# Feed-forward stage of a hybrid decoder layer: another order for the group copy of up values, and other engines for the weight splits

## Chip, cores and metric

The kernel runs on the 8 cores of one Trainium2 chip. Its time is the device time of the slowest core, in microseconds; 468.66 us is the median of 3 runs before the change.

## The reference

A decoder layer on x (1 x 1024 x 1024, float32): a token mixer (gated linear attention and a linear recurrence), cross-attention to 256 memory tokens, then a convolutional feed-forward part, then a last RMSNorm. The change is in the feed-forward part only:

```
hf = RMSNorm(x)
gate, up = split(hf @ w_ffn_in)          # 1024 x 2816 each
gate = causal depthwise conv, width 3 (gate)
f = silu(gate) * up
x = x + f @ w_ffn_out                    # 2816 x 1024
return RMSNorm(x)
```

## The kernel before

Each core owns 128 of the 1024 tokens. Up to the cross-attention it does what its tokens need of the token mixer; the feed-forward part works on its own 128 tokens (130 for the gate, since the convolution looks back two). There is no exchange between cores.

All weights come through one stream of 512 KB slots in a fixed order (`ORDER`). SP issues the loads in that order into 15 raw buffers, and each waits until the slot that held the buffer before has been used or split. In the feed-forward stage iteration t of 22 asks for gate tile t, up tile 4 + t (in t = 0 up tiles 0 to 4) and, from t = 3, output tile t - 3. So output lags by `OUT_LAG` = 3 and up runs ahead by `UP_AHEAD` = 4.

Gate weights are used as they are. Up and output weights are split for the matmul into a rounded part `w_hi` and the rest `w_lo` = raw - `w_hi`, three matmuls each (`up_slot` L1050, `out_part` L1078). The five pairs of `w_hi` and `w_lo` buffers are used in turn by all splits in stream order, and a rounding waits until TensorE has used the slot that had the pair before. Who splits: GpSimd does all up tiles and output tiles 18 to 21 (`hi` L481, `lo` L486); ScalarE rounds output tiles 0 to 17 (`round_out`, L1119) and VectorE subtracts (`rest_out`, L1329). `hi_by` and `lo_by` say which, and the semaphore counts follow from them.

The order of work in iteration t, each engine going strictly down its list:

- TensorE: gate tile t (L613, waits until VectorE has read gate t - 2); `turn_up(t)` (L1066), which transposes one tile of `u_tok` and needs the group's copy; up tile 4 + t (L1050); output tile t - 3 (L1078). In t = 3 it also adds x to the output sum.
- ScalarE: every fourth iteration the group copy `keep_up` (L1284), which takes four finished up tiles from PSUM to `u_tok`; `conv` (L1294); SiLU (L1297); `round_out(t - 1)` (L1119); `f_hi` (L1304).
- VectorE: `gate` (L1679); two steps of the convolution (L1683, L1686); up times the norm (L1689); times SiLU (L1693), that is `f_new`; `rest_out(t - 1)` (L1329); `f_lo` (L1673).

In the loop of ScalarE, before:

```
if t % UP_GROUP == 0 and t <= OUT_BY_POOL:
    keep_up(t // UP_GROUP)
...
act.activation(conv[t % 2][:, :], conv[t % 2][:, :], ACT.Silu).then_inc(s_sl, 1)
if 0 < t <= OUT_BY_POOL:
    round_out(t - 1)
act.wait_ge(s_f, t + 1)
```

Of the kernel before, what the change touches and what calls it, by code (L numbers as in the profile page):

```python
# [52 lines left out]
FF_TILES = D_FF // P  # L53
OUT_LAG = 3

UP_GROUP = HALF // P
UP_AHEAD = UP_GROUP

OUT_BY_POOL = FF_TILES - UP_AHEAD

F32 = mybir.dt.float32
F32R = mybir.dt.float32r
# [8 lines left out]
ORDER = ([("xr", 0), ("xr", 1), ("xg", 0), ("xg", 1), ("xg", 2), ("xg", 3), ("xr", 2), ("og", 0), ("og", 1),  # L71
          ("xr", 3), ("og", 2), ("gk", 0), ("og", 3), ("q", 0), ("q", 1), ("k", 0), ("k", 1)]
         + [("xk", i) for i in range(4)] + [("v", i) for i in range(4)] + [("xk", 4), ("xk", 5)]
         + [("xt", i) for i in range(PRE)] + [("xk", i) for i in range(6, 8)] + [("mix", i) for i in range(8)]
         + [("xv", i) for i in range(4)] + [("xq", i) for i in range(8)] + [("xv", i) for i in range(4, 8)]
         + [("xo", i) for i in range(8)])
# [6 lines left out]
SLOT = {key: n for n, key in enumerate(ORDER)}  # L83
# [60 lines left out]
SPLIT_AT = {n: i for i, n in enumerate(SPLIT_SLOTS)}  # L144


def hi_by(n):
    return "act" if ORDER[n][0] == "out" and ORDER[n][1] < OUT_BY_POOL else "pool"


def lo_by(n):
    return "dve" if ORDER[n][0] == "out" and ORDER[n][1] < OUT_BY_POOL else "pool"


HI_COUNT = {n: sum(hi_by(m) == hi_by(n) for m in SPLIT_SLOTS if m <= n) for n in SPLIT_SLOTS}
LO_COUNT = {n: sum(lo_by(m) == lo_by(n) for m in SPLIT_SLOTS if m <= n) for n in SPLIT_SLOTS}


# [15 lines left out]
def build(nc, xT, xtok, xown, memT, wstream, params, w_gk, w_rg_a, w_rg_x, gain_rows, marks_in, y):  # L174
    ctx = ExitStack()
    with ctx:
# [128 lines left out]
        def col(name, i=0):  # L305
            return par[:, PARAMS[name] + i:PARAMS[name] + i + 1]
# [15 lines left out]
        def sem(name):  # L322
            return ctx.enter_context(nc.semaphore(name))
# [3 lines left out]
        def raw(n):  # L327
            return raw_bufs[RAW_OF[n][0]]

        def loaded(n):  # L330

            place, _, uses = RAW_OF[n]
            return s_raw[place], 16 * uses
# [52 lines left out]
        s_f, s_fhi, s_flo = sem("f_product"), sem("f_hi_done"), sem("f_ready")  # L386
# [82 lines left out]
        def _(pool):  # L469
# [14 lines left out]
            def lo(n):  # L484
                pool.wait_ge(s_hi[hi_by(n)], HI_COUNT[n])
                pool.tensor_tensor(w_lo[:, SPLIT_AT[n] % SPLIT, :], raw(n)[:, :],  # L486
                                   w_hi[:, SPLIT_AT[n] % SPLIT, :].bitcast(F32), ALU.subtract).then_inc(s_lo["pool"], 1)
# [82 lines left out]
            for n in SPLIT_SLOTS[2:]:  # L570
                if hi_by(n) == "pool":
                    hi(n)
                if n == SLOT["gk", 0]:

                    pool.wait_ge(s_hi["pool"], HI_COUNT[n])
                    pool.tensor_tensor(w_lo[:, SPLIT_AT[n] % SPLIT, :], raw(n)[:, :],
                                       w_hi[:, SPLIT_AT[n] % SPLIT, :].bitcast(F32), ALU.subtract).then_inc(s_gkw, 1)
                    pool.wait_ge(s_gkw, 1)
                    beside, rest = (w[:, SPLIT_AT[n] % SPLIT, :].rearrange("p (k n) -> p k n", k=KT)[:, :, GK_REST:GK_ROWS]
                                    for w in (w_hi, w_lo))  # L580
                    pool.tensor_scalar(beside, rest.bitcast(F32), 1.0, 1.0, ALU.mult,
                                       ALU.mult).then_inc(s_lo["pool"], 1)
                elif lo_by(n) == "pool":
                    lo(n)
                for stage in after.get(ORDER[n], ()):
                    stage()
# [518 lines left out]
        def _(act):  # L1105
# [3 lines left out]
                step.settle()  # L1109
                step(act.activation(table[:, :], eps[:, :], function))  # L1110

            def round_out(t):

                n = SLOT["out", t]
                i = SPLIT_AT[n]
                act.wait_ge(*loaded(n))

                act.wait_ge(*used(SPLIT_SLOTS[i - SPLIT]))
                act.activation(w_hi[:, i % SPLIT, :], raw(n)[:, :], ACT.Identity).then_inc(s_hi["act"], 1)  # L1119
# [157 lines left out]
            def keep_up(g):  # L1277

                act.wait_ge(s_uu, min((g + 1) * UP_GROUP, FF_TILES))
                if g >= 2:  # L1280

                    act.wait_ge(s_utt, (g - 1) * UP_GROUP)
                width = min(UP_GROUP, FF_TILES - g * UP_GROUP) * P
                act.activation(u_tok[g % 2][:, 0:width], ps[:, UP_BANK + g % 2, 0:width], ACT.Identity).then_inc(s_ute, 1)  # L1284

            for t in range(FF_TILES):
                if t % UP_GROUP == 0 and t <= OUT_BY_POOL:
                    keep_up(t // UP_GROUP)
                if t == OUT_BY_POOL + 1 and FF_TILES % UP_GROUP:

                    keep_up(FF_TILES // UP_GROUP)

                act.wait_ge(s_gue, t + 1)
                act.activation(conv[t % 2][:, :], gate[t % 2][:, HALO:], ACT.Identity,  # L1294
                               scale=col("conv_ffn_w", 3 * t + 2), bias=col("conv_ffn_b", t)).then_inc(s_cv0, 1)
                act.wait_ge(s_cv, t + 1)
                act.activation(conv[t % 2][:, :], conv[t % 2][:, :], ACT.Silu).then_inc(s_sl, 1)  # L1297
                if 0 < t <= OUT_BY_POOL:
                    round_out(t - 1)
                act.wait_ge(s_f, t + 1)  # L1300
                if t >= 4:

                    act.wait_ge(s_out, t - 3)
                act.activation(f_hi[t % 4][:, :], f_new[t % 2][:, :], ACT.Identity).then_inc(s_fhi, 1)  # L1304
# [16 lines left out]
        @block.vector  # L1321
        def _(dve):
            step = Steps(dve, s_dve)
            def rest_out(t):

                n = SLOT["out", t]
                i = SPLIT_AT[n]
                dve.wait_ge(s_hi["act"], HI_COUNT[n])
                dve.tensor_tensor(w_lo[:, i % SPLIT, :], raw(n)[:, :],  # L1329
                                  w_hi[:, i % SPLIT, :].bitcast(F32), ALU.subtract).then_inc(s_lo["dve"], 1)  # L1330
# [340 lines left out]
            def f_rest(t):  # L1671
                dve.wait_ge(s_fhi, t + 1)
                dve.tensor_tensor(f_lo[t % 4][:, :], f_new[t % 2][:, :], f_hi[t % 4][:, :].bitcast(F32),  # L1673
                                  ALU.subtract).then_inc(s_flo, 1)

            for t in range(FF_TILES):
                c, g, f = conv[t % 2], gate[t % 2], f_new[t % 2]
                dve.wait_ge(s_gu, t + 1)
                dve.tensor_tensor(g[:, :], ps[:, GATE_BANK + t % 2, 0:N], own_rstd[:, :], ALU.mult).then_inc(s_gue, 1)  # L1679

                dve.wait_ge(s_cv0, t + 1)
                dve.wait_ge(s_gue, t + 1)
                step(dve.scalar_tensor_tensor(c[:, :], g[:, 1:OWN + 1], col("conv_ffn_w", 3 * t + 1), c[:, :],  # L1683
                                              ALU.mult, ALU.add))
                step.settle()
                dve.scalar_tensor_tensor(c[:, :], g[:, 0:OWN], col("conv_ffn_w", 3 * t), c[:, :],  # L1686
                                         ALU.mult, ALU.add).then_inc(s_cv, 1)
                dve.wait_ge(s_utt, t + 1)
                dve.tensor_tensor(f[:, :], ps[:, UP_TURNED_BANK + t % 2, 0:OWN], own_rstd[:, HALO:],  # L1689
                                  ALU.mult).then_inc(s_ue, 1)  # L1690
                dve.wait_ge(s_ue, t + 1)
                dve.wait_ge(s_sl, t + 1)
                dve.tensor_tensor(f[:, :], f[:, :], c[:, :], ALU.mult).then_inc(s_f, 1)  # L1693
                if 0 < t <= OUT_BY_POOL:
                    rest_out(t - 1)
                dve.wait_ge(s_f, t + 1)
                f_rest(t)


            dve.wait_ge(s_gain, 16)  # L1700
# [93 lines left out]
```

## Time and profile before

| | |
|---|---|
| median of 3 runs | 468.66 us (468.55 to 469.28) |
| the profiled execution, span of its slowest core (7) | 474.0 us |
| the other cores in it | 459.2 to 471.5 us |
| busy on core 7: TensorE, VectorE, GpSimd, ScalarE | 412.9, 302.0, 268.7, 162.4 us |
| feed-forward stage on core 7, first `gate` of VectorE to the end of its last `f_lo` | 330.6 to 467.0 us |

No time of the profiled execution is given beside its span; the span is 1.1% above the median of the runs. Busy time is a sum over stages with different limits, so the stage is read by itself. In a timeline a row is one instruction (or a run of the same): its start and duration in us, engine, line, result and operands; in brackets the idle time of the engine before it and what ended that.

### The profile page before, as it was taken

What the parts mean: (1) busy time and instruction counts of PE and PEld (TensorE: products, weight loads), DVE (VectorE), ACT (ScalarE), POOL (GpSimd) and SP (SyncE); (2) the same over time, 40 slices, a digit from 0 to 9 for tenths busy, and PEclk for the clock granted to TensorE, in tenths of its full rate; (3) what the DMA queues carried; (4) which work ended last, traced back from release to release, by engine and by line L of the source; (5) the groups of instructions that cost most, each with busy time, mean ns of one, the idle gap of its engine ahead of it and who ended that gap; (6) DMA issues with size and microseconds to landing.
All of it is one profiled execution on the core that took longest, in us unless ns stands there. A gap on an engine that the chain in (4) does not pass through costs nothing.

```text
span 474.0 us, 6336 instructions; the slowest of 8 cores (459.2 to 474.0 us)
## 1 busy us (share of the span) xinstructions
PE 412.9 (87%) x2424; PEld 357.6 (75%) x2424; DVE 302.0 (64%) x451; ACT 162.4 (34%) x282; POOL 268.7 (57%) x173
## 2 busy tenths in 40 slices
PE   5999996399989809999999999999969969698964
PEld 4689885167658809999897987999957959587953
DVE  1986994999988998223243014224785867767884
ACT  3772024717294013322131204143233233324224
POOL 3996699461993931870019557803942837463660
PEclk9999999689979957999999988888876868779978
DMA  7974331006123730101799995067863957849001
GB/s 171 333 244 138 122 134 50 39 2 220 32 101 99 257 134 0 46 1 36 233 290 328 349 338 203 1 212 248 294 248 109 288 201 228 299 146 327 22 1 44
DMA packets 23069, 77.86 MB, mean 164 GB/s; under 512 B 3680, under 2 KB 4096, under 8 KB 22912
## 3 DMA queue, kind: packets, MB, share of 16 engines
q1 hardware_dynamic: 22176, 74.59, 47.6%
q10 hardware_dynamic: 864, 2.88, 2.0%
q8 instruction: 19, 0.31, 0.3%
q14 instruction: 10, 0.08, 0.1%
HBM read 76.94 MB, written 0.52 MB: 163 GB/s over the span
## 4 chain that ended last, share of the span: by engine, by line
PE 40%; DVE 35%; ACT 8%; issue 6%; POOL 5%; DMA 4%; SPq 1%; DVEq 0%; ACTq 0%; POOLq 0%
PE ps L613 11%; PE ps L811 4%; DVE f_lo L1673 4%; DVE lru_xc L1377 4%; DVE conv L1683 4%; PE ps L956 3%; PE ps L677 3%; DVE bsum L1482 3%; PE ps L1050 3%; DMA raw_gla<-wstream 3%; DVE conv L1686 3%; PE ps L621 3%; ACT w_hi L1119 2%; POOL w_lo L486 2%; ACT conv L1294 2%
## 5 line engine op out<-in xcount | busy, mean ns | idle before, releaser
L486 POOL TENSOR_TENSOR w_lo<-raw_own,w_hi 128x1024 fp32r<-128x1024 f32 x29 | 77.0, 2657 | 2.4
L481 POOL TENSOR_SCALAR w_hi<-raw_gla 128x1024 fp32r<-128x1024 f32 x20 | 24.1, 1203 | 86.1 <-DMA raw_gla<-wstream 39.8
L481 POOL TENSOR_SCALAR w_hi<-raw_own 128x1024 fp32r<-128x1024 f32 x30 | 39.6, 1319 | 52.4 <-PE ps L603 19.1
L486 POOL TENSOR_TENSOR w_lo<-raw_gla,w_hi 128x1024 fp32r<-128x1024 f32 x20 | 50.1, 2507 | 1.7
L613 PEld LDWEIGHTS ps<-ht,raw_h 128*128 128x128 f32 x208 | 29.4, 223 | 1.1 <-issue 0.4
L613 PE MATMUL ps<-ht,raw_h 128*128 128x130 f32 x208 | 29.6, 308 | 0.0
L1294 ACT ACTIVATE conv<-gate,par 128x128 f32<-128x128 f32 x22 | 10.9, 494 | 51.5 <-DVE gate L1679 51.5
L1683 DVE SCALAR_TENSOR_TENSOR conv<-gate,par,conv 128x128 f32<-128x128 f32 x22 | 18.2, 827 | 13.9 <-ACT conv L1294 13.9
L1050 PE MATMUL ps<-w_hi,ht_hi 128*128 128x512 f32 (+1 forms) x48 | 22.2, 463 | 0.0
L613 PE MATMUL ps<-h_own,raw_h 128*128 128x130 f32 x64 | 10.5, 341 | 13.4 <-ACT vT L1193 13.4
L1673 DVE TENSOR_TENSOR f_lo<-f_new,f_hi 128x128 fp32r<-128x128 f32 x22 | 20.8, 945 | 1.8 <-ACT f_hi L1304 1.8
L621 PE MATMUL ps<-a_hi,w_hi 128*128 128x512 f32 x64 | 20.5, 402 | 1.2 <-DVE lru_xr L1359 1.2
L562 POOL TENSOR_SCALAR lru_xc_hi<-lru_xc 128x512 fp32r<-128x512 f32 x8 | 5.9, 740 | 27.3 <-DVE lru_xc L1377 27.3
L1157 ACT ACTIVATE lru_ra<-ps,par 128x512 f32<-128x512 f32 x8 | 5.5, 688 | 45.7 <-PE ps L651 45.6
L1066 PE MATMUL ps<-ident,u_tok 128*128 128x128 f32 x22 | 7.2, 326 | 15.6 <-ACT u_tok L1284 15.6
L613 PEld LDWEIGHTS ps<-h_own,raw_h 128*128 128x128 f32 x64 | 10.3, 255 | 13.6 <-issue 13.6
L1050 PE MATMUL ps<-w_hi,ht_lo 128*128 128x512 f32 (+1 forms) x48 | 20.4, 426 | 0.0
L1050 PE MATMUL ps<-w_lo,ht_hi 128*128 128x512 f32 (+1 forms) x48 | 20.4, 424 | 0.0
L621 PE MATMUL ps<-a_lo,w_hi 128*128 128x512 f32 x64 | 20.2, 397 | 0.0
L621 PE MATMUL ps<-a_hi,w_lo 128*128 128x512 f32 x64 | 20.1, 396 | 0.0
L613 PEld LDWEIGHTS ps<-h_own,raw_own 128*128 128x128 f32 x160 | 19.0, 190 | 1.4 <-issue 1.0
L1078 PE MATMUL ps<-w_hi,f_hi 128*128 128x512 f32 x44 | 16.9, 467 | 3.2 <-DVE w_lo L1329 1.9
(291 smaller groups left out, 1228.5 us busy)
## 6 DMA issues: line engine op xcount, KB each, us to landing
raw_own<-wstream SPq DMA_DIRECT2D x54, 512.0 KB, 6.1
raw_gla<-wstream SPq DMA_DIRECT2D x39, 512.0 KB, 7.5
raw_h<-wstream SPq DMA_DIRECT2D x28, 512.0 KB, 6.5
x<-xT SPq DMA_DIRECT2D x7, 512.0 KB, 10.8
raw_own<-xtok SPq DMA_DIRECT2D x7, 512.0 KB, 4.0
raw_h<-wstream ACTq DMA_DIRECT2D x4, 512.0 KB, 7.2
mem_raw<-memT SPq DMA_DIRECT2D x1, 1024.0 KB, 5.8
raw_own<-wstream SPq DMA_DIRECT2D x2, 384.0 KB, 8.8
```

The lines of the kernel that those rows point to most:

```text
L481: pool.tensor_scalar(w_hi[:, i % SPLIT, :], raw(n)[:, :], 1.0, 1.0, ALU.mult, ALU.mult).then_inc(s_hi["pool"], 1)
L486: pool.tensor_tensor(w_lo[:, SPLIT_AT[n] % SPLIT, :], raw(n)[:, :], w_hi[:, SPLIT_AT[n] % SPLIT, :].bitcast(F32), ALU.subtract).then_inc(s ...
L613: mm = pe.matmul(out, w[:, k * P:(k + 1) * P], rhs(k), start=(i == 0), stop=(i == KT - 1))
L621: mm = pe.matmul(out[:, b, :], w[:, SPLIT_AT[n] % SPLIT, ws], h[:, k, b * HALF:(b + 1) * HALF], start=(k == 0 and m == 0), stop=(k == KT - ...
L677: mm = pe.matmul(main[n][:, b, :], w[:, n, ws], h[:, k, b * HALF:(b + 1) * HALF], start=(k == 0 and m == 0), stop=(k == KT - 1 and m == 2))
L811: mm = pe.matmul(out, w[:, SPLIT_AT[n] % SPLIT, k * P:(k + 1) * P], kt[:, c, :], start=(c == 0 and k % 2 == 0 and m == 0), stop=(c == PRE ...
L1050: mm = pe.matmul(ps[:, UP_BANK + g % 2, 0:width], h[:, k, :], w[:, SPLIT_AT[n] % SPLIT, r * width:(r + 1) * width], start=(k == 0 and p == ...
L1078: mm = pe.matmul(ps[:, OUT_BANK + b, :], f[t % 4][:, :], w[:, SPLIT_AT[n] % SPLIT, b * HALF:(b + 1) * HALF], start=(t == 0 and p == 0), st ...
L1294: act.activation(conv[t % 2][:, :], gate[t % 2][:, HALO:], ACT.Identity, scale=col("conv_ffn_w", 3 * t + 2), bias=col("conv_ffn_b", t)).th ...
L1377: ins = dve.scalar_tensor_tensor(b["xc"][:, back:], b["xr"][:, 0:S - back], tap[3 - back], b["xc"][:, back:], ALU.mult, ALU.add)
L1673: dve.tensor_tensor(f_lo[t % 4][:, :], f_new[t % 2][:, :], f_hi[t % 4][:, :].bitcast(F32), ALU.subtract).then_inc(s_flo, 1)
L1683: step(dve.scalar_tensor_tensor(c[:, :], g[:, 1:OWN + 1], col("conv_ffn_w", 3 * t + 1), c[:, :], ALU.mult, ALU.add))
```

## The change

Output weights are split by ScalarE and VectorE for all tiles, and so are up tiles 7 to 21 (`UP_BY_POOL` = 4 + 3); GpSimd keeps up tiles 0 to 6. In iteration t = 1 to 15 both engines first take up tile 6 + t; ScalarE does so ahead of `conv`, VectorE behind `gate`. Output tiles follow the list `OUT_TURN`: tile t - 1 in iterations 1 to 16, two tiles in 17 and 18, one in 19 and 20. ScalarE rounds them ahead of SiLU instead of behind it. The group copy of groups 1 to 4 moves from the start of t = 4, 8, 12, 16 to behind `conv` of t = 3, 7, 11, 15, that of the last group from t = 19 to t = 18, and that of group 0 to ahead of the loop. `f_lo` of tile t moves to the next iteration, behind `gate`.

```
--- before.py
+++ after.py
@@ -56,7 +56,9 @@
 UP_GROUP = HALF // P
 UP_AHEAD = UP_GROUP
 
-OUT_BY_POOL = FF_TILES - UP_AHEAD
+UP_BY_POOL = UP_AHEAD + OUT_LAG
+OUT_TURN = {i: [i - 1] for i in range(1, 17)}
+OUT_TURN.update({17: [16, 17], 18: [18, 19], 19: [20], 20: [21]})
 
 F32 = mybir.dt.float32
 F32R = mybir.dt.float32r
@@ -144,12 +146,17 @@
 SPLIT_AT = {n: i for i, n in enumerate(SPLIT_SLOTS)}
 
 
+def beside_ffn(n):
+    kind, i = ORDER[n]
+    return kind == "out" or kind == "up" and i >= UP_BY_POOL
+
+
 def hi_by(n):
-    return "act" if ORDER[n][0] == "out" and ORDER[n][1] < OUT_BY_POOL else "pool"
+    return "act" if beside_ffn(n) else "pool"
 
 
 def lo_by(n):
-    return "dve" if ORDER[n][0] == "out" and ORDER[n][1] < OUT_BY_POOL else "pool"
+    return "dve" if beside_ffn(n) else "pool"
 
 
 HI_COUNT = {n: sum(hi_by(m) == hi_by(n) for m in SPLIT_SLOTS if m <= n) for n in SPLIT_SLOTS}
@@ -1109,9 +1116,9 @@
                 step.settle()
                 step(act.activation(table[:, :], eps[:, :], function))
 
-            def round_out(t):
-
-                n = SLOT["out", t]
+            def round_weights(kind, t):
+
+                n = SLOT[kind, t]
                 i = SPLIT_AT[n]
                 act.wait_ge(*loaded(n))
 
@@ -1283,20 +1290,21 @@
                 width = min(UP_GROUP, FF_TILES - g * UP_GROUP) * P
                 act.activation(u_tok[g % 2][:, 0:width], ps[:, UP_BANK + g % 2, 0:width], ACT.Identity).then_inc(s_ute, 1)
 
+            keep_up(0)
             for t in range(FF_TILES):
-                if t % UP_GROUP == 0 and t <= OUT_BY_POOL:
-                    keep_up(t // UP_GROUP)
-                if t == OUT_BY_POOL + 1 and FF_TILES % UP_GROUP:
-
-                    keep_up(FF_TILES // UP_GROUP)
-
+                if t and UP_AHEAD + 2 + t < FF_TILES:
+                    round_weights("up", UP_AHEAD + 2 + t)
                 act.wait_ge(s_gue, t + 1)
                 act.activation(conv[t % 2][:, :], gate[t % 2][:, HALO:], ACT.Identity,
                                scale=col("conv_ffn_w", 3 * t + 2), bias=col("conv_ffn_b", t)).then_inc(s_cv0, 1)
+                if t % UP_GROUP == UP_GROUP - 1 and t < FF_TILES - UP_GROUP:
+                    keep_up(t // UP_GROUP + 1)
+                elif t == FF_TILES - UP_GROUP:
+                    keep_up(FF_TILES // UP_GROUP)
+                for i in OUT_TURN.get(t, ()):
+                    round_weights("out", i)
                 act.wait_ge(s_cv, t + 1)
                 act.activation(conv[t % 2][:, :], conv[t % 2][:, :], ACT.Silu).then_inc(s_sl, 1)
-                if 0 < t <= OUT_BY_POOL:
-                    round_out(t - 1)
                 act.wait_ge(s_f, t + 1)
                 if t >= 4:
 
@@ -1321,9 +1329,9 @@
         @block.vector
         def _(dve):
             step = Steps(dve, s_dve)
-            def rest_out(t):
-
-                n = SLOT["out", t]
+            def rest_weights(kind, t):
+
+                n = SLOT[kind, t]
                 i = SPLIT_AT[n]
                 dve.wait_ge(s_hi["act"], HI_COUNT[n])
                 dve.tensor_tensor(w_lo[:, i % SPLIT, :], raw(n)[:, :],
@@ -1677,6 +1685,10 @@
                 c, g, f = conv[t % 2], gate[t % 2], f_new[t % 2]
                 dve.wait_ge(s_gu, t + 1)
                 dve.tensor_tensor(g[:, :], ps[:, GATE_BANK + t % 2, 0:N], own_rstd[:, :], ALU.mult).then_inc(s_gue, 1)
+                if t:
+                    f_rest(t - 1)
+                if t and UP_AHEAD + 2 + t < FF_TILES:
+                    rest_weights("up", UP_AHEAD + 2 + t)
 
                 dve.wait_ge(s_cv0, t + 1)
                 dve.wait_ge(s_gue, t + 1)
@@ -1691,10 +1703,9 @@
                 dve.wait_ge(s_ue, t + 1)
                 dve.wait_ge(s_sl, t + 1)
                 dve.tensor_tensor(f[:, :], f[:, :], c[:, :], ALU.mult).then_inc(s_f, 1)
-                if 0 < t <= OUT_BY_POOL:
-                    rest_out(t - 1)
-                dve.wait_ge(s_f, t + 1)
-                f_rest(t)
+                for i in OUT_TURN.get(t, ()):
+                    rest_weights("out", i)
+            f_rest(FF_TILES - 1)
 
 
             dve.wait_ge(s_gain, 16)
```

## Rows read from the trace of the kernel before

**Rows 1.** Waits of core 7, 325 to 474 us: total, times, longest (us).
```profile
PE ps L1066 <- ACT u_tok L1284: 15.6, 5, 4.1
```

**Rows 2.** Windows of core 7 (columns in the first line).
```profile
core 7: us, PE busy (x) PEld busy (x) DVE busy (x) ACT busy (x) POOL busy (x), PEclk, DMA share, GB/s
...
255.00:270.00 15.00, 14.34 (x91) 12.43 (x91) 1.85 (x4) 3.12 (x5) 10.02 (x6) 1.00 1.01 344
...
300.00:315.00 15.00, 15.00 (x108) 14.73 (x107) 4.39 (x15) 3.97 (x12) 5.88 (x4) 0.81 0.27 76
...
384.00:411.40 27.40, 23.77 (x116) 20.85 (x116) 19.63 (x29) 8.51 (x17) 15.73 (x8) 0.76 0.66 227
```

**Rows 3.** Timeline of VectorE, core 7: start, duration, instruction, idle before.
```profile
356.93 0.28 DVE L1679 TENSOR_TENSOR gate<-ps,own_rstd 128x130 f32<-128x130 f32 x1
...
384.56 0.28 DVE L1679 TENSOR_TENSOR gate<-ps,own_rstd 128x130 f32<-128x130 f32 x1
...
391.52 0.29 DVE L1679 TENSOR_TENSOR gate<-ps,own_rstd 128x130 f32<-128x130 f32 x1 [1.95 <-PE ps L613]
...
402.60 2.46 DVE L1673 TENSOR_TENSOR f_lo<-f_new,f_hi 128x128 fp32r<-128x128 f32 x1
...
436.11 0.28 DVE L1679 TENSOR_TENSOR gate<-ps,own_rstd 128x130 f32<-128x130 f32 x1
...
436.96 0.35 DVE L1683 SCALAR_TENSOR_TENSOR conv<-gate,par,conv 128x128 f32<-128x128 f32 x1 [0.56 <-ACT conv L1294]
...
438.14 0.29 DVE L1693 TENSOR_TENSOR f_new<-f_new,conv 128x128 f32<-128x128 f32 x1 [0.25 <-ACT conv L1297]
...
439.02 1.22 DVE L1329 TENSOR_TENSOR w_lo<-raw_own,w_hi 128x1024 fp32r<-128x1024 f32 x1 [0.59 <-ACT w_hi L1119]
...
440.16 0.28 DVE L1673 TENSOR_TENSOR f_lo<-f_new,f_hi 128x128 fp32r<-128x128 f32 x1
...
440.44 0.29 DVE L1679 TENSOR_TENSOR gate<-ps,own_rstd 128x130 f32<-128x130 f32 x1
...
443.36 3.33 DVE L1329 TENSOR_TENSOR w_lo<-raw_h,w_hi 128x1024 fp32r<-128x1024 f32 x1
...
466.69 0.29 DVE L1673 TENSOR_TENSOR f_lo<-f_new,f_hi 128x128 fp32r<-128x128 f32 x1 [0.45 <-ACT f_hi L1304]
```

**Rows 4.** Timeline of GpSimd, core 7.
```profile
401.49 3.43 POOL L486 TENSOR_TENSOR w_lo<-raw_own,w_hi 128x1024 fp32r<-128x1024 f32 x1
```

**Rows 5.** Timeline of VectorE, core 4.
```profile
369.80 0.28 DVE L1679 TENSOR_TENSOR gate<-ps,own_rstd 128x130 f32<-128x130 f32 x1
...
397.29 0.28 DVE L1679 TENSOR_TENSOR gate<-ps,own_rstd 128x130 f32<-128x130 f32 x1
```

**Rows 6.** Timeline of TensorE, core 5.
```profile
403.08 0.27 PE L1066 MATMUL ps<-ident,u_tok 128*128 128x128 f32 x1
...
407.71 0.27 PE L1066 MATMUL ps<-ident,u_tok 128*128 128x128 f32 x1
```

**Rows 7.** Window of core 5 around them (columns as in rows 2).
```profile
401.00:406.00 5.00, 5.00 (x32) 4.43 (x32) 3.82 (x6) 0.78 (x3) 3.45 (x2) 1.00 0.36 98
```

**Rows 8.** Timeline of TensorE, core 7.
```profile
349.89 2.31 PE L613 MATMUL ps<-ht,raw_h 128*128 128x130 f32 x16
...
391.31 0.31 PE L1066 MATMUL ps<-ident,u_tok 128*128 128x128 f32 x1
...
396.74 0.31 PE L1066 MATMUL ps<-ident,u_tok 128*128 128x128 f32 x1
...
411.43 0.36 PE L1066 MATMUL ps<-ident,u_tok 128*128 128x128 f32 x1 [3.66 <-ACT u_tok L1284]
```

**Rows 9.** Timeline of ScalarE, core 7.
```profile
410.80 0.58 ACT L1284 ACTIVATE u_tok<-ps 128x512 f32<-128x512 f32 x1
...
437.95 1.04 ACT L1119 ACTIVATE w_hi<-raw_own 128x1024 fp32r<-128x1024 f32 x1
...
438.90 0.29 ACT L1304 ACTIVATE f_hi<-f_new 128x128 fp32r<-128x128 f32 x1
```

## The prediction

> **What bounds the kernel now.** I read four views of the feed-forward stage, the last third of core 7's span, and take these in order. First the waits: TensorE stood 15.6 us before `turn_up` in five stalls, each for ScalarE's group copy `u_tok` [rows 1]. That looks like a late copy, but a late copy can be a symptom. Second the windows: in a stretch of four iterations VectorE was busy 19.6 of 27.4 us, GpSimd 15.7, TensorE 23.8 at a mean granted clock of 0.76 [rows 2]. Third VectorE's own timeline, where `gate` (L1679) marks each iteration. `gate` 4 is at 356.93 and `gate` 8 at 384.56: 27.6 us for four iterations; the last `f_lo` ends at 466.98 [rows 3]. Only about once in four iterations VectorE waits for TensorE (1.95 us before the `gate` at 391.52); otherwise TensorE waits for it. The same small instruction takes 0.28 us in one place and 2.46 us in another, and the `f_lo` that took 2.46 us ended at 405.06, just after GpSimd's `w_lo` (401.49 for 3.43 us, to 404.92) [rows 3, 4]. VectorE is thus held up while GpSimd subtracts weights. Fourth, core 4: it goes from its `gate` 8 at 369.80 to `gate` 12 at 397.29 in 27.5 us, the same as core 7, though its clock was another: core 5, on the same die, shows TensorE's full iteration at 4.63 us (403.08 to 407.71) with a granted clock of 1.00 [rows 5 to 7], core 7 at 5.43 us (391.31 to 396.74) [rows 8] with 0.81. A block does not follow TensorE's clock, so TensorE is not its limit. The bound is the chain DVE to ACT to DVE of one iteration, stretched by GpSimd; the late copy comes from it, because the copy of a group stood behind `f_hi` of the iteration before.
>
> **The change, part by part.**
>
> *Splits moved.* GpSimd keeps up tiles 0 to 6. It loses 15 up and 4 output splits; ScalarE gains 19 roundings of 1.04 us [rows 9] and VectorE 19 subtractions of 1.22 us where GpSimd is quiet [rows 3]. Added work: 19.8 us ScalarE, 23.2 us VectorE. The duration is not settled by this alone: one such subtraction beside GpSimd took 3.33 us [rows 3], so 1.22 and 3.33 are the ends. I take 1.22, since after up 6 GpSimd has no more work. I now build VectorE's iteration, from its `gate` at 0, out of the undisturbed iteration from 436.11 to 440.44 (4.33 us, one subtraction in it, 1.14 us from its start to the next instruction) [rows 3]. `f_lo` of the tile before now runs at 0.28, in the gap where VectorE waited 0.56 us for ScalarE's first `conv`: no cost. The up subtraction runs from 0.48 to 1.62. `conv` then starts at 1.62 in place of 0.85. From `conv` to the product it is 438.14 - 436.96 = 1.18, so the product could start at 2.80. But ScalarE now rounds the output weights *ahead* of SiLU, and for that it waits until TensorE has used the up slot of this same iteration. What is queued behind that wait on ScalarE is SiLU, `f_hi` and the next up rounding, and VectorE's product waits for SiLU. TensorE's iteration is 396.74 - 391.31 = 5.43 us at the clock of core 7 [rows 8]; less the gate tile's 2.2 us, up and output slots are 1.6 us each, and the up slot ends about 1.7 us after `gate`. The rounding goes from 1.8 to 2.7 (0.95 us from its start to the next instruction, 437.95 to 438.90 [rows 9]), SiLU to 3.0, the product from 3.1 to 3.4, the output subtraction to 4.6. So VectorE needs 4.6 us per iteration, 0.9 less than TensorE: **TensorE becomes the bound**. ScalarE's next up rounding follows `f_hi` at about 3.8 to 4.8; VectorE wants it at 5.43 + 0.48. If that cover went, each late microsecond would be VectorE's.
>
> *Group copy moved.* It is issued after the first `conv` of t = 3, 7, 11, 15 and waits for the up slot that the output rounding waits for as well. It delays the rest of that iteration by about 0.5 us (0.58 us long [rows 9]), to 5.1 us, still under 5.43; and it is done 3 us before TensorE's next `turn_up`. Cost nothing, covered by TensorE's gate and output slots; the stall goes. With VectorE at 4.6 us it would mostly go even with the copy in its old place, so I put nearly all of the gain on the splits.
>
> *Loads.* No transfer is added, and SP's order stays. The raw buffers of up tiles are freed by VectorE about two iterations ahead of their use, and SP waits for the gate buffers before them anyway. Three loads of 512 KB per 5.43 us are 290 GB/s; the block now moves 227, and the queue has moved 344 at a full share [rows 2]. At that rate three loads take 4.6 us: under 5.43, so nothing, but a floor.
>
> *Start, t = 0 to 3.* TensorE already ran through these tiles and finished the matmuls of gate 4 at 349.89 + 2.31 = 352.2 [rows 8], while VectorE read them at 356.93. With VectorE at under 5 us an iteration it is there in time: 4.7 us won. Up 7 now comes by two engines after `f_hi` 0, around 338, before TensorE wants it.
>
> *Middle, t = 4 to 15.* 436.11 - 356.93 = 79.2 us now. After: 12 x 5.43 = 65.2. Won: 14.0. In it lie the stalls, 3.66 us in the one at 411.43 [rows 8], and the slower matmuls behind them that bring the mean clock of such a block to 0.76 [rows 2].
>
> *End, t = 16 to 21.* 466.98 - 436.11 = 30.9 now. After: t = 16 at TensorE's 5.43; t = 17 and 18 carry two output splits each, 2 x 0.95 on ScalarE before SiLU and 2 x 1.14 behind the product: 5.7, and 6.0 with the last group copy; t = 19 and 20 one split, 3.6 each; t = 21 as now 3.06. Sum 27.4. Won: 3.5. VectorE bounds here; TensorE's gate, turn and output slot are 3.9 us.
>
> Sum: 4.7 + 14.0 + 3.5 = 22.2 us. Against the profiled execution: its span of 474.0 becomes 451.8. That execution is 1.1% above the median of 468.66; the gain is in absolute time, from blocks whose length did not follow the clock, so I take it off the median: **446.5 us**.
>
> **A rule against it.** VectorE is the busiest engine of the bounding chain, and the change gives it 23 us more. The Trainium skill, page Perfetto Trace Analysis, section Optimizing Scalar/DVE Operations, says that when VectorE is saturated, work may be handed to ScalarE or even GpSimd; this is the reverse. It adds that these two share a read port, so that moves between them might not help. By the first half the stage would grow; that is the last rival below.
>
> **Rivals.**
> - *Higher clock.* If the slowest core is granted full clock through the stage, TensorE's iteration is 4.63 us [rows 6, 7], equal to the loads' 4.6: 14 iterations x 0.8 = 11 more, 435 us. Against: with TensorE busy throughout, core 7 was granted 0.81 at 300 to 315 [rows 2], and the change makes TensorE busier. 8%.
> - *ScalarE's order becomes the chain.* If nothing overlaps, an iteration is 4.33 + 1.14 + 0.95 (rounding ahead of SiLU) = 6.4 us: t = 4 to 15 wins 2, the ends 3: 464; between that and the forecast if some overlap remains. For: strict order on ScalarE, a wait for this iteration's up slot ahead of SiLU. Against: 0.9 us slack. 10%.
> - *Loads bound.* If they stay at 227 GB/s, an iteration takes 6.9 us and the middle wins nothing; what remains at the start and end is small: 467. Against: the 344. 3%.
> - *The change does less than it says:* stalls stay though GpSimd is quiet (15.6 us of the gain lost): 462. 2%.
> - *Slower.* VectorE's long instructions are not GpSimd's doing. Then its durations stay, and 23.2 us are added, of which only the idle time spent on TensorE (about 2 us per four iterations, 10 in all) takes some: 468.7 + 13 = 482. It decides as soon as VectorE needs over 79.2 / 12 = 6.6 us per iteration. Against: the end of `f_lo` with the end of GpSimd's subtraction, and undisturbed iterations as soon as GpSimd waits. 5%.
>
> The forecast itself has 72%. Its own bounds: 441 (the wait before output 0 and higher clock at the end, where core 7's matmuls already ran faster) to 452 (0.3 us slack lost per iteration). For eight in ten I reach toward both neighbours: 438 to 455. About 0.2%, 1 us, is what a measurement of this kernel can tell from no change: faster 0.93, within 0.01, slower 0.06.
>
> **What would show it.** `gate` of VectorE every 5.4 us from t = 4 to 17, each with a wait for TensorE of up to 0.9 us; `f_lo` at 0.28 us and subtractions at 1.22 throughout; no stall before `turn_up`; GpSimd empty after about 340; two long iterations, t = 17 and 18. Wrong if: `f_lo` or `conv` stay above 1 us with GpSimd idle; ScalarE's SiLU is late and `gate` waits for nothing; TensorE waits for a load; or the granted clock of the stage falls under 0.81.

## The result and the profile after

The changed kernel takes 429.48 us (median of 4 runs, 429.10 to 430.39), the kernel before 468.97 beside it; the ratio is 0.9165, 95% interval 0.9143 to 0.9186. That is 39.5 us less where 22.2 were forecast, and below the range. (Ratios here leave out executions in which one die ran slower than the other; where such executions lie in a median, the ratio is the number to read.)

Two of the changed kernel's cores, the one that ended last (0) and the one read below (3), with span and mean granted clock (the eight lie at 422.0 to 427.2 us and 0.940 to 0.958):

```profile
core 0: 427.2 us, clock 0.940
...
core 3: 422.3 us, clock 0.950
```

The feed-forward stage on core 3, in windows (the columns of [rows 2]):

```profile
core 3: us, PE busy (x) PEld busy (x) DVE busy (x) ACT busy (x) POOL busy (x), PEclk, DMA share, GB/s
345.00:370.00 25.00, 25.00 (x159) 22.38 (x158) 20.10 (x44) 16.90 (x31) 0.00 (x0) 1.00 0.99 325
370.00:395.00 25.00, 25.00 (x168) 22.72 (x167) 19.52 (x43) 15.15 (x28) 0.00 (x0) 1.00 1.01 331
```

TensorE is busy all the time at a granted clock of 1.00, GpSimd not at all, and the queue's share is 0.99 to 1.01 at 325 to 331 GB/s. [rows 2] had 23.8 of 27.4 us, 0.76, 15.7 us and 0.66 at 227 GB/s. VectorE's marks of the stage on the same core, `gate` 0, 4, 11, 16 and the last `f_lo` (line numbers have moved: `gate` is L1687 now, `f_lo` L1681):

```profile
316.40 0.29 DVE L1687 TENSOR_TENSOR gate<-ps,own_rstd 128x130 f32<-128x130 f32 x1
...
334.20 0.29 DVE L1687 TENSOR_TENSOR gate<-ps,own_rstd 128x130 f32<-128x130 f32 x1
...
366.10 0.29 DVE L1687 TENSOR_TENSOR gate<-ps,own_rstd 128x130 f32<-128x130 f32 x1 [0.32 <-PE ps L620]
...
389.43 0.28 DVE L1687 TENSOR_TENSOR gate<-ps,own_rstd 128x130 f32<-128x130 f32 x1
...
414.93 0.29 DVE L1681 TENSOR_TENSOR f_lo<-f_new,f_hi 128x128 fp32r<-128x128 f32 x1 [0.38 <-ACT f_hi L1312]
```

The middle, t = 4 to 15, is 55.2 us long, against 79.2 in [rows 3], and `gate` now waits for TensorE: about 0.3 us in 8 of the 12 iterations. TensorE's turns on core 0 are 4.66 us apart:

```profile
361.52 0.27 PE L1073 MATMUL ps<-ident,u_tok 128*128 128x128 f32 x1
...
366.18 0.27 PE L1073 MATMUL ps<-ident,u_tok 128*128 128x128 f32 x1
```

No wait for `u_tok` is left among TensorE's waits; these are all of core 0 from 318 us on:

```profile
PE ps L1085 <- DVE f_lo L1681: 2.2, 2, 1.3
...
PEld ps L1085 <- DVE w_lo L1337: 1.7, 1, 1.7
PEld ps L1085 <- issue: 1.3, 1, 1.3
```

One iteration on core 7 (t = 11, with a group copy), VectorE and ScalarE:

```profile
368.53 0.29 DVE L1687 TENSOR_TENSOR gate<-ps,own_rstd 128x130 f32<-128x130 f32 x1 [0.32 <-PE ps L620]
...
368.74 0.28 DVE L1681 TENSOR_TENSOR f_lo<-f_new,f_hi 128x128 fp32r<-128x128 f32 x1
368.86 0.50 ACT L1298 ACTIVATE conv<-gate,par 128x128 f32<-128x128 f32 x1 [0.49 <-DVE gate L1687]
...
368.94 1.22 DVE L1337 TENSOR_TENSOR w_lo<-raw_own,w_hi 128x1024 fp32r<-128x1024 f32 x1
...
370.02 0.60 ACT L1291 ACTIVATE u_tok<-ps 128x512 f32<-128x512 f32 x1 [0.67 <-PE ps L1057]
...
370.08 0.34 DVE L1695 SCALAR_TENSOR_TENSOR conv<-gate,par,conv 128x128 f32<-128x128 f32 x1
...
370.52 1.05 ACT L1126 ACTIVATE w_hi<-raw_own 128x1024 fp32r<-128x1024 f32 x1
...
371.47 0.30 ACT L1307 ACTIVATE conv<-conv 128x128 f32<-128x128 f32 x1
371.87 0.29 DVE L1705 TENSOR_TENSOR f_new<-f_new,conv 128x128 f32<-128x128 f32 x1 [0.86 <-ACT conv L1307]
372.08 1.22 DVE L1337 TENSOR_TENSOR w_lo<-raw_own,w_hi 128x1024 fp32r<-128x1024 f32 x1
372.19 0.31 ACT L1312 ACTIVATE f_hi<-f_new 128x128 fp32r<-128x128 f32 x1 [0.43 <-DVE f_new L1705]
372.41 1.04 ACT L1126 ACTIVATE w_hi<-raw_h 128x1024 fp32r<-128x1024 f32 x1
...
373.21 0.29 DVE L1687 TENSOR_TENSOR gate<-ps,own_rstd 128x130 f32<-128x130 f32 x1
```

This is the order that the prediction built: `f_lo` in the gap, the up subtraction at 0.41 us after `gate`, copy and output rounding behind the up slot, then SiLU, product (3.34 us after `gate`) and output subtraction. `f_lo` and `conv` have their short durations, but for one `conv` in t = 0 (1.81 us from 318.15 on core 3), where GpSimd still subtracts up tile 6 (317.44 for 2.37 us).

### The profile page after: what moved, and what is told of

Read it like the earlier page. It is cut to its first block, busy times and chain, and to the rows that moved or that the text cites. A ratio compares the mean times of both kernels' runs of the same rounds, so it can differ in the third digit from the quotient of the medians.

```text
span 427.2 us, 6314 instructions; the slowest of 8 cores (422.0 to 427.2 us)
## 1 busy us (share of the span) xinstructions
PE 382.7 (90%) x2424; PEld 333.2 (78%) x2424; DVE 280.5 (66%) x470; ACT 181.0 (42%) x301; POOL 195.2 (46%) x135
## 4 chain that ended last, share of the span: by engine, by line
PE 63%; DVE 26%; ACT 4%; issue 2%; DMA 2%; POOL 2%; SPq 1%; DVEq 0%; ACTq 0%
PE ps L620 17%; PE ps L1057 7%; PE ps L1085 5%; PE ps L963 5%; PE ps L818 5%; DVE lru_xc L1385 4%; PE ps L684 4%; PE ps L932 3%; DVE bsum L1490 3%; PE ps L628 3%; PE ps L610 3%; DVE lru_ix L1407 2%; DMA raw_own<-wstream 2%; PE ps L992 2%; DVE small L1431 1%
## 5 line engine op out<-in xcount | busy, mean ns | idle before, releaser
L493 POOL TENSOR_TENSOR w_lo<-raw_own,w_hi 128x1024 fp32r<-128x1024 f32 x22 | 58.6, 2664 | 1.8
L488 POOL TENSOR_SCALAR w_hi<-raw_own 128x1024 fp32r<-128x1024 f32 x23 | 31.4, 1365 | 28.6 <-PE ps L610 19.2
L488 POOL TENSOR_SCALAR w_hi<-raw_gla 128x1024 fp32r<-128x1024 f32 x11 | 11.5, 1046 | 51.1 <-DMA raw_gla<-wstream 38.3
L493 POOL TENSOR_TENSOR w_lo<-raw_gla,w_hi 128x1024 fp32r<-128x1024 f32 x11 | 26.0, 2362 | 0.9
L620 PE MATMUL ps<-h_own,raw_h 128*128 128x130 f32 x64 | 10.6, 341 | 13.4 <-ACT vT L1200 13.4
L1057 PE MATMUL ps<-w_hi,ht_hi 128*128 128x512 f32 (+1 forms) x48 | 19.6, 407 | 0.0
L620 PE MATMUL ps<-h_own,raw_own 128*128 128x130 f32 x160 | 19.4, 276 | 0.1
L1385 DVE SCALAR_TENSOR_TENSOR lru_xc<-lru_xr,par,lru_xc 128x1023 f32<-128x1023 f32 (+2 forms) x12 | 18.9, 1579 | 0.4
L1343 DVE SCALAR_TENSOR_TENSOR a_lo<-x,par,a_hi 128x1024 fp32r<-128x1024 f32 (+1 forms) x9 | 12.0, 1333 | 10.5 <-ACT a_hi L1136 7.8
L610 PE MATMUL ps<-m_hi,w_hi 128*128 128x256 f32 x64 | 18.6, 290 | 0.0
L1337 DVE TENSOR_TENSOR w_lo<-raw_gla,w_hi 128x1024 fp32r<-128x1024 f32 x15 | 18.3, 1219 | 0.0
L610 PE MATMUL ps<-m_lo,w_hi 128*128 128x256 f32 x64 | 18.1, 283 | 0.0
```

The lines of the kernel that those rows point to most:

```text
L488: pool.tensor_scalar(w_hi[:, i % SPLIT, :], raw(n)[:, :], 1.0, 1.0, ALU.mult, ALU.mult).then_inc(s_hi["pool"], 1)
L610: mm = pe.matmul(out, w[:, SPLIT_AT[n] % SPLIT, ws], h[:, k, cols], start=first and m == 0, stop=last and m == 2)
L620: mm = pe.matmul(out, w[:, k * P:(k + 1) * P], rhs(k), start=(i == 0), stop=(i == KT - 1))
L1057: mm = pe.matmul(ps[:, UP_BANK + g % 2, 0:width], h[:, k, :], w[:, SPLIT_AT[n] % SPLIT, r * width:(r + 1) * width], start=(k == 0 and p == ...
L1337: dve.tensor_tensor(w_lo[:, i % SPLIT, :], raw(n)[:, :], w_hi[:, i % SPLIT, :].bitcast(F32), ALU.subtract).then_inc(s_lo["dve"], 1)
L1385: ins = dve.scalar_tensor_tensor(b["xc"][:, back:], b["xr"][:, 0:S - back], tap[3 - back], b["xc"][:, back:], ALU.mult, ALU.add)
```

## Experiments

**1. Which clock do the median executions have?** The kernel before, unchanged, profiled anew.

> The kernel before, unchanged. The profile after shows TensorE's feed-forward iteration at 4.66 us with a granted clock of 1.00 on every core, where the profile of before, which the prediction used, showed 0.81 on core 7 and a span of 474.0, 5 us above the median time. Theory A: that profiled execution was one with a lowered clock, and the median runs of before were not; then this run's slowest core has a mean clock over 0.9 and its stage, first gate to last f_lo, still takes 134 to 138 us, since VectorE's chain bounds it at either clock. Theory B: the kernel before always runs at the low clock and the change raises it; then the slowest core here shows about 0.88 and 0.81 in the stage.

Measured: 469.15 us, ratio 1.0005 (0.9989 to 1.0022). Spans and clocks, and VectorE's `gate` 0, 4, 16 and last `f_lo` on its slowest core, 3:

```profile
core 0: 463.4 us, clock 0.920
...
core 3: 465.4 us, clock 0.917
```

```profile
320.67 0.29 DVE L1679 TENSOR_TENSOR gate<-ps,own_rstd 128x130 f32<-128x130 f32 x1
...
346.72 0.29 DVE L1679 TENSOR_TENSOR gate<-ps,own_rstd 128x130 f32<-128x130 f32 x1
...
425.94 0.28 DVE L1679 TENSOR_TENSOR gate<-ps,own_rstd 128x130 f32<-128x130 f32 x1
...
458.04 0.29 DVE L1673 TENSOR_TENSOR f_lo<-f_new,f_hi 128x128 fp32r<-128x128 f32 x1 [0.45 <-ACT f_hi L1304]
```

Theory A. The clock of the eight cores is 0.917 to 0.931 where the first profile's core 7 had 0.876, and the slowest span is 465.4 in place of 474.0. The stage takes 137.7 us (136.4 on core 7 in the first profile), in it the middle 79.2 us in both, to a tenth: at either clock the same. The profile that the prediction read was of an execution in which some cores had a lowered clock; this one and that of the changed kernel are called undisturbed below. TensorE's stalls before `turn_up` add up to 23.9 us on core 3 here, against 15.6 on core 7 there: a faster TensorE only waits longer for VectorE's chain.

**2. TensorE's length in both kernels.** The clock can't be set, so TensorE's iteration was lengthened by work, alike in both kernels. The three extra matmuls write a bank that the tile's own matmuls then start anew:

```
+                if t:
+                    for k in range(3):
+                        pe.matmul(ps[:, GATE_BANK + t % 2, 0:N], raw(n)[:, k * P:(k + 1) * P], ht[:, k, :],
+                                  start=True, stop=True)
```

> The kernel before with three more gate matmuls in each iteration from t = 1 (their sums are overwritten by the tile's own): TensorE's iteration grows from 4.66 by 3 x 0.22 to 5.3 us, close to the 5.43 that core 7 showed at its lower clock. Theory A (before the change VectorE's chain bounds, so TensorE's length is hidden): 468 to 472 us. Theory B (TensorE's length is on the path in both kernels): 21 x 0.67 = 14 more, 480 to 483.

> The changed kernel with the same three matmuls. Theory A (after the change TensorE bounds): the iteration is 5.3 us; 17 x 0.67 plus some of it at the end: 11 to 14 more than 429.5, 440 to 443.5. The gain of the change falls from 39.5 to about 28 us, which is what the prediction's sum should give with 5.3 us, and shows that the clock taken for TensorE decided its size. Theory B (something beside TensorE's length set the gain): under 434.

Measured: the kernel before 468.64 us, ratio 0.9995 (0.9970 to 1.0019): hidden completely. The changed kernel 442.9 us, ratio 0.9436 (0.9385 to 0.9487). Its `gate` on core 0:

```profile
365.77 0.29 DVE L1691 TENSOR_TENSOR gate<-ps,own_rstd 128x130 f32<-128x130 f32 x1 [0.99 <-PE ps L620]
...
371.11 0.29 DVE L1691 TENSOR_TENSOR gate<-ps,own_rstd 128x130 f32<-128x130 f32 x1 [0.99 <-PE ps L620]
...
376.45 0.29 DVE L1691 TENSOR_TENSOR gate<-ps,own_rstd 128x130 f32<-128x130 f32 x1 [0.99 <-PE ps L620]
```

5.34 us an iteration. The gain falls from 39.5 to 26 us. On core 3 of both profiles the stage of the kernel before stays at 137.9 us (137.7 above), and that of the changed kernel grows from 98.8 to 110.3: its middle by 8.8 us (55.2 to 64.0), its start by 2.0 and its end, where VectorE bounds, by 0.7. So the stage gives 11.5 of the median's 13.4 us; the other 1.9 lie outside it and were not traced. Theory A in both: TensorE's length counts for nothing before, and after it counts in full in the middle. This one term, its iteration, sets most of the size of the gain.

**3. GpSimd's subtraction put back, work that nobody waits for.** Changed kernel; the operands are two spare buffers.

```
+            for t in range(4, 19):
+                pool.wait_ge(s_gue, t + 1)
+                pool.tensor_tensor(spare_out[:, :], spare_in[:, :], spare_in[:, :], ALU.subtract)...
```

> The changed kernel; GpSimd does one more 128x1024 subtraction of spare buffers in each of the iterations 4 to 18, started by VectorE's gate, that nobody waits for. Theory A (GpSimd's subtractions hold up VectorE): VectorE's instructions of 0.28 us behind gate again take 1 to 2.5 us, its iteration is 4.3 + 2.4 = 6.7 us instead of 4.66: 15 x 2 = 30 us more, 455 to 464 us. Theory B (VectorE was slow for another reason): unchanged, 429 to 431 us.

Measured: 442.77 us, ratio 0.9445 (0.9413 to 0.9476). On its core 7:

```profile
350.36 0.29 DVE L1697 TENSOR_TENSOR gate<-ps,own_rstd 128x130 f32<-128x130 f32 x1
...
350.76 1.22 DVE L1347 TENSOR_TENSOR w_lo<-raw_own,w_hi 128x1024 fp32r<-128x1024 f32 x1
350.79 2.94 POOL L602 TENSOR_TENSOR spare_out<-spare_in 128x1024 f32<-128x1024 f32 x1 [2.76 <-DVE gate L1697]
...
351.89 1.98 DVE L1705 SCALAR_TENSOR_TENSOR conv<-gate,par,conv 128x128 f32<-128x128 f32 x1
...
356.05 0.29 DVE L1697 TENSOR_TENSOR gate<-ps,own_rstd 128x130 f32<-128x130 f32 x1
```

GpSimd's subtraction ends at 353.73; VectorE's `conv`, issued at 351.89, takes 1.98 us instead of 0.35 and ends at 353.87. So theory A, at about half of the price I gave it: the iteration is 5.69 us, not 6.7. The first part of GpSimd's 2.94 us lies beside VectorE's own subtraction, which had begun first, so VectorE is held for 1.98 - 0.35 = 1.63 us; with its own iteration of 4.06 us (experiment 7) that makes 5.69. The Trainium skill, page SBUF — State Buffer, section Who interferes with whom, calls the pair of ports that VectorE shares with GpSimd an exclusive lock. The trace agrees: the two ends are 0.14 us apart, and GpSimd's subtraction takes 1.90 us in t = 16, where VectorE has none beside it.

**4. GpSimd's subtraction taken away, nothing else moved.** Kernel before; for up tiles 7 to 21 and output tiles 18 to 21 only 8 of 1024 columns of `w_lo` are made, the rest is left out.

```
-                pool.tensor_tensor(w_lo[:, SPLIT_AT[n] % SPLIT, :], raw(n)[:, :], ...
+                cs = slice(0, 8 if ORDER[n][0] == "out" or ORDER[n][0] == "up" and ORDER[n][1] >= 7 else 1024)
+                pool.tensor_tensor(w_lo[:, SPLIT_AT[n] % SPLIT, cs], raw(n)[:, cs], ...
```

> The kernel before, with GpSimd's subtraction for up tiles 7 to 21 and output tiles 18 to 21 done over 8 of 1024 columns (the rest of w_lo is left out). Nothing else moves: no added work on ScalarE or VectorE, the group copy in its old place. Theory A (GpSimd's subtractions are what stretched VectorE, and the late copy followed from it): TensorE becomes the bound at 4.66 us an iteration, the stalls before turn_up go, and with less VectorE work at the end the time is 424 to 430. Theory B (the order of the chain needs the change too): 440 or more, with stalls before turn_up left.

Measured: 432.63 us, ratio 0.9227 (0.9203 to 0.9250), 2.6 us over the upper end of theory A and far from B. Of the 39.5 us, 36 come with the subtractions gone, the group copy still in its old place; of TensorE's stalls before `turn_up` one of 2.4 us is left. Core 0's `gate` 4, 5, 8 and 9:

```profile
338.55 0.29 DVE L1680 TENSOR_TENSOR gate<-ps,own_rstd 128x130 f32<-128x130 f32 x1
...
344.42 0.29 DVE L1680 TENSOR_TENSOR gate<-ps,own_rstd 128x130 f32<-128x130 f32 x1 [1.53 <-PE ps L614]
...
358.98 0.28 DVE L1680 TENSOR_TENSOR gate<-ps,own_rstd 128x130 f32<-128x130 f32 x1
...
363.64 0.28 DVE L1680 TENSOR_TENSOR gate<-ps,own_rstd 128x130 f32<-128x130 f32 x1
```

From `gate` 7 to 15 the iteration is 4.66 us, TensorE's, so what GpSimd still does there (a rounding and 8 columns each time) costs nothing. The 3.2 us that are missing lie around it: `gate` 0 to 4 take 20.1 us (17.8 in the changed kernel), 1.9 us of the difference in t = 0, where one `conv` takes 1.01 us (not 0.35) and the product 0.85 (not 0.29) beside GpSimd's roundings; t = 4 and 5 take 5.87 and 5.12 behind the one stall; the end is 1.2 us shorter. GpSimd needs 0.20 us for the 8 columns where VectorE is quiet and 1.05 beside VectorE's subtraction, which then takes 1.62 instead of 1.22: each holds the other up.

**5. The group copy alone**, in the kernel before, and **the group copy left behind**, in the changed one:

```
 e2: kernel before                          e1: changed kernel
-if t % UP_GROUP == 0 and t <= 18:         -if t % UP_GROUP == UP_GROUP - 1 and ...:
-    keep_up(t // UP_GROUP)                -    keep_up(t // UP_GROUP + 1)
+if t % UP_GROUP == UP_GROUP - 1 and ...:  +if t and t % UP_GROUP == 0 and t <= 18:
+    keep_up(t // UP_GROUP + 1)            +    keep_up(t // UP_GROUP)
```

> The kernel before with the group copy moved and nothing else. Theory A: VectorE's chain beside GpSimd stays the bound; the waits move from turn_up to other places; 463 to 469 us. Theory B: the five stalls of 15.6 us and the slow matmuls behind them go: 448 to 455 us.

> The changed kernel with the group copy back at the start of t = 4, 8, 12, 16 (last group t = 19). Theory A (the late copy was only a symptom of VectorE's stretched chain): ScalarE is done with f_hi about 3.6 us after gate, the copy ends near 4.2, TensorE wants it at 4.66: no stall or a few tenths, 429 to 431 us. Theory B (the copy's place was a cause): stalls of 2 to 3 us at five turns with slower matmuls behind, 440 to 445 us.

Measured: 466.16 us (ratio 0.9938, 0.9915 to 0.9960) and 430.96 us (0.9196, 0.9166 to 0.9225). Theory A in both. Moved alone the copy brings 2.9 us (by the ratio) of the 39.5, and TensorE still stalls before `turn_up` (core 1): the copy now stands behind `conv`, and `conv` waits for VectorE's `gate`:

```profile
342.93 0.44 PE L1066 MATMUL ps<-ident,u_tok 128*128 128x128 f32 x1 [2.62 <-ACT u_tok L1284]
...
369.37 0.48 PE L1066 MATMUL ps<-ident,u_tok 128*128 128x128 f32 x1 [5.40 <-ACT u_tok L1284]
...
396.29 0.48 PE L1066 MATMUL ps<-ident,u_tok 128*128 128x128 f32 x1 [5.39 <-ACT u_tok L1284]
```

Left behind it costs 1.5 us, less than the two intervals tell apart. The 15.6 us in [rows 1] named the last link of a stretched chain, not its cause.

**6. Pieces of the order.** Changed kernel, one piece undone in each: the roundings of up tiles left to GpSimd (e3), `f_lo` back in its own iteration (e4), the output rounding behind SiLU (e5).

```
e3  -    return "act" if beside_ffn(n) else "pool"
    +    return "act" if ORDER[n][0] == "out" else "pool"
    ...
e4  -                if t:
    -                    f_rest(t - 1)
    ...
    +                dve.wait_ge(s_f, t + 1)
    +                f_rest(t)
e5      act.activation(conv..., ACT.Silu).then_inc(s_sl, 1)
    +   for i in OUT_TURN.get(t, ()):
    +       round_weights("out", i)
```

> The changed kernel with the roundings of up tiles 7 to 21 left to GpSimd (one operand from memory); VectorE still subtracts. Theory A (only instructions with two operands in memory collide): VectorE's rows stay at 0.28 and 1.22 us, time 428 to 431. Theory B (every GpSimd instruction holds VectorE up): one us more on VectorE in each iteration, 0.4 of it slack: about 0.6 x 15 = 9 us, 438 to 440.

> The changed kernel with f_lo back at the end of its own iteration. It leaves the gap before conv and costs VectorE 0.2 to 0.3 us of chain per iteration; VectorE's slack at 4.66 us is 0.1 to 0.4 us, and it bounds the last five iterations. Theory A: within 0.5% above the changed kernel, 429 to 432. Theory B (no slack at all at this clock): 22 x 0.3 = 6 us, 435 to 437.

> The changed kernel with the output rounding behind SiLU on ScalarE, as before. Then SiLU does not wait for the up slot, but VectorE's output subtraction waits for the rounding (0.95 us behind SiLU) and f_hi comes later. From the rows of the changed kernel: product at 2.8 in place of 3.1, rounding done at 3.7, subtraction to 4.9 us: 0.2 over TensorE's 4.66. Theory A: the middle 0.2 x 12 slower, the end faster or the same: 430 to 434. Theory B (the rounding ahead of SiLU was holding the chain): 425 to 428.

Measured: e3 430.08 us (0.9177, 0.9157 to 0.9196), e4 431.03 (0.9195, 0.9171 to 0.9220), e5 ratio 0.9267 (0.9226 to 0.9308), so 434 us. In e3 the time is theory A's and the mechanism theory B's: a rounding on GpSimd, one operand, does hold VectorE up, but the slack takes nearly all of it (the iteration is 4.70 us in most of the middle, 4.9 at most). On core 7:

```profile
360.50 1.04 POOL L488 TENSOR_SCALAR w_hi<-raw_gla 128x1024 fp32r<-128x1024 f32 x1 [3.52 <-PE ps L1085]
360.69 0.99 DVE L1679 TENSOR_TENSOR f_lo<-f_new,f_hi 128x128 fp32r<-128x128 f32 x1
```

`f_lo` took 0.99 us and ended at 361.68, GpSimd's rounding at 361.54. e4 is as forecast by A and not separated from the changed kernel; e5 is slower by 1%: VectorE then waits 0.59 us for the rounding before its output subtraction and the iteration is 4.74 us (core 7). So the rounding ahead of SiLU, which one rival made a chain of its own, helps.

**7. What stands behind TensorE.** Changed kernel; the gate of tiles 4 to 21 is summed over 4 of 8 k tiles, half the sum left out.

```
-                project(..., before=before).then_inc(s_gu, 1)
+                project(..., order=range(KT if t < 4 else KT // 2), before=before).then_inc(s_gu, 1)
 ...
```

> The changed kernel with the gate matmuls of tiles 4 to 21 over four of eight k tiles (half the sum left out): TensorE's iteration falls from 4.66 to 3.8 us. It asks what stands close behind TensorE. Theory A (loads at 4.6 us for three slots and VectorE at 4.3 to 4.6): the iteration stays at 4.4 to 4.6 us, 426 to 429. Theory B (TensorE alone bounds): 3.9 us, 414 to 418.

Measured: 424.61 us, ratio 0.9050 (0.9021 to 0.9078). Neither: the iteration is 4.06 us from `gate` 3 to 15, which is VectorE's (at TensorE's 3.8 it would have been less; at the loads' 4.6 more). `gate` 4, 5, 17 and 18 on core 0:

```profile
334.76 0.29 DVE L1688 TENSOR_TENSOR gate<-ps,own_rstd 128x130 f32<-128x130 f32 x1
...
338.83 0.29 DVE L1688 TENSOR_TENSOR gate<-ps,own_rstd 128x130 f32<-128x130 f32 x1
...
387.25 0.29 DVE L1688 TENSOR_TENSOR gate<-ps,own_rstd 128x130 f32<-128x130 f32 x1
...
394.14 0.29 DVE L1688 TENSOR_TENSOR gate<-ps,own_rstd 128x130 f32<-128x130 f32 x1
```

The loads' floor of 4.6 us did not bind in these 12 iterations: the raw buffers hold 15 slots, five iterations, and this lead is used up first. Then it binds: ScalarE waits 1.28 us for a weight load, and iteration 17 takes 6.89 us (5.5 in the changed kernel).

**8. The end.** Changed kernel with output tiles 18 to 21 back on GpSimd (e11), and two versions meant to be faster: the last two (e12) or four (e13) output tiles not split at all but multiplied as float32, one matmul per bank with the product itself as its operand.

```
e11 -    return kind == "out" or kind == "up" and i >= UP_BY_POOL
    +    return kind == "out" and i < 18 or kind == "up" and i >= UP_BY_POOL
    -OUT_TURN.update({17: [16, 17], 18: [18, 19], 19: [20], 20: [21]})
    +OUT_TURN.update({17: [16, 17]})
e12 ...
    +                if t >= WHOLE_FROM:
    +                    pe.wait_ge(s_f, t + 1)
    +                    for b in range(2):
    +                        mm = pe.matmul(ps[:, OUT_BANK + b, :], f_whole[t - WHOLE_FROM][:, :],
    +                                       raw(n)[:, b * HALF:(b + 1) * HALF], start=False, ...)
```

> The changed kernel with output tiles 18 to 21 split by GpSimd as before. Theory A (GpSimd's subtractions at the end cost more than VectorE's own): the end from gate 16, 25.8 us in the changed kernel and 32.4 in the kernel before, grows by 3 to 7 us: 432 to 437. Theory B (GpSimd is idle there and takes four splits off the engine that bounds the end): 425 to 428.

> The changed kernel with output tiles 20 and 21 not split: one float32 matmul per bank in place of three, from the product itself. ScalarE and VectorE lose two splits and the last f_hi and f_lo; TensorE gains about 0.4 us a tile. VectorE bounds the end (gates 19 to 21 are 3.4 us apart), so it should win 2 x 1.1 + 0.5 there until TensorE, with 17.3 + 0.8 us of work from gate 18 on, bounds: 1 to 1.5 us, about 428. Rival: TensorE gets the added work on its path: 430 or more.

> As the one before, for output tiles 18 to 21. VectorE loses four splits, TensorE gains 1.7 us. If TensorE bounds the end by then, no better than with two tiles: 428 to 430. If VectorE still bounded it: 426 to 427.

Measured: e11 433.14 us (0.9240, 0.9218 to 0.9263), theory A. The product takes 2.28 and the two subtractions 5.38 us together, where VectorE's own are 2.35 (core 2):

```profile
402.46 2.28 DVE L1705 TENSOR_TENSOR f_new<-f_new,conv 128x128 f32<-128x128 f32 x1 [1.23 <-ACT conv L1307]
404.67 5.38 DVE L1337 TENSOR_TENSOR w_lo<-raw_h,w_hi 128x1024 fp32r<-128x1024 f32 x2
409.97 0.28 DVE L1687 TENSOR_TENSOR gate<-ps,own_rstd 128x130 f32<-128x130 f32 x1
```

e12 428.29 us (0.9124, 0.9098 to 0.9151), e13 429.06 (0.9160, 0.9135 to 0.9184). e12's median is 1.2 us under the changed kernel's, as forecast, but the intervals overlap: not shown to be faster. With four tiles nothing more comes: in both versions TensorE works through the end without a wait for VectorE (in the changed kernel it has three, of 3.9 us in all), so its own work bounds there.

## Why the prediction was wrong, step by step

The sum went by three terms. Core 3 of the two undisturbed profiles (experiment 1 and the changed kernel) gives each:

| | before, us | after, us | won | forecast |
|---|---|---|---|---|
| start, `gate` 0 to 4 | 26.1 | 17.8 | 8.3 | 4.7 |
| middle, `gate` 4 to 16 | 79.2 | 55.2 | 24.0 | 14.0 |
| end, `gate` 16 to the last `f_lo` | 32.4 | 25.8 | 6.6 | 3.5 |
| sum | 137.7 | 98.8 | 38.9 | 22.2 |

- **The step that failed** is "After: 12 x 5.43", TensorE's iteration taken from core 7 of a profile with a lowered clock. The undisturbed profile of the changed kernel has a clock of 1.00 there and shows 4.66 us in ten of the twelve iterations, after 4.06 and 4.54 in the first two, where VectorE still catches up; 4.60 on average. 12 x (5.43 - 4.60) = 10.0 is all that the middle missed. The start contains the same term: `gate` 0 to 4 take 17.8 us where the forecast had 21.6, and up to the end of gate 4's matmuls TensorE was busy 20.6 us at 0.81 (before, core 7) and 17.0 at 1.00 (after, core 3). Of the 3.1 us that the end missed, 0.7 are this term (t = 16 in 4.7 us where the forecast had 5.4). Experiment 2 puts most of the term back by work: the gain falls to 26 us, against the 22.2 of the forecast.
- The sign was in the rows and was read past: "a block does not follow TensorE's clock" says that the length before tells nothing of the clock of the median executions, and the span of 474.0 already stood above the median of 468.66. The text took the gain "off the median" since the time before is independent of the clock, but the time after is not. The rival *Higher clock* had the mechanism, 4.63 us and 435 us, with a chance of 8%; its argument against, that a busier TensorE gets less clock, was taken from one core of that same profile. One reading was loose: core 5's clock was taken for core 4's as both are on one die, but core 7 is on that die too. Core 4's own clock, 0.88 from 369.8 to 397.3 us against core 7's 0.76, still carries the argument that a block does not follow the clock.
- *What bounds before* was right: VectorE's chain, stretched by GpSimd (experiments 3, 4), TensorE hidden (about 14 us more of TensorE's work, 21 x 0.67, changed nothing), the late copy a symptom (5).
- *TensorE becomes the bound* was right, with VectorE's iteration close behind: 4.3 to 4.7 us where 4.6 to 5.1 stood, since VectorE's waits for the up slot shrink with TensorE's clock.
- *Copy at no cost* held; *loads at no cost* held, though the queue's share is now full. A second floor at 4.6 us stands right beside TensorE; experiment 7 runs into it late.
- *End*: VectorE bounds it as forecast. Its iterations 17 to 20 are 5.51, 5.76, 3.42 and 3.42 us where 5.7, 6.0, 3.6 and 3.6 stood. Half of what was missed is the kernel before, 30.9 us on core 7 where the undisturbed profile has 32.4.
- *A rule against it.* By the advice to hand work off a saturated VectorE (the Trainium skill, page Perfetto Trace Analysis, section Optimizing Scalar/DVE Operations) the opposite move was due, and the rival beside it had 482 us. The same section warns that GpSimd and VectorE share a read port, so that moves between these two might not help; the trace agrees, 2.46 us for an `f_lo` of 0.28 beside GpSimd's subtraction. The trace says why the advice did not apply: a good part of VectorE's busy time was held time. Busy 19.6 of 27.4 us before, it is busy 20.1 of 25 after with twice the weight subtractions in each iteration.
- The other rivals fell: nothing of ScalarE's order became a chain (5, 6), no load was late, the change did what it says.

## What to carry to other kernels

When a change moves the bound to TensorE, price its iteration at the clock of the executions that the comparison counts, and look first whether the profiled span agrees with the median and whether other cores show another clock; if not, give both values as forecasts, not one as a rival. Read the duration of the same small instruction in several places before believing that an engine is full: 0.28 us beside 2.46 us is time held by another engine, and moving the other engine's work onto the held one can free more than it adds. The wait that a profile names longest may be the last link of a chain, and moving that link alone brought 7% of the gain here.

## What the runs showed of the hardware

In the first profile of the kernel before, the granted clock was 0.81 on cores 0, 1, 6 and 7 from about 270 us on and 1.00 on the others up to 315 us, with the same code. Later it was the other way round on one die: from 436 to 450 us cores 2 and 3 showed 0.81, cores 0 and 1 0.98 and 1.00. The window 285 to 300 us, core 7, then core 2:

```profile
285.00:300.00 15.00, 15.00 (x71) 11.97 (x70) 5.57 (x8) 6.10 (x20) 11.95 (x7) 0.81 0.41 149
```

```profile
285.00:300.00 15.00, 15.00 (x115) 13.78 (x114) 4.09 (x13) 3.44 (x9) 12.31 (x7) 1.00 0.12 39
```

In the changed kernel TensorE is busy without a gap from 315 to 390 us on all eight cores at 1.00, so a busy TensorE alone does not bring the lower value. What does was not found. A one-operand instruction on GpSimd holds VectorE as a two-operand one does (experiment 6, `f_lo` 0.99 us instead of 0.28), and VectorE's subtraction holds GpSimd's in turn (experiment 4).
